# Low parts of nine weight tiles by an adding DMA, fewer convolution taps on TensorE, and another order in the first two tiles

## The diff under test

1. TensorE's taps go from 6 to 4 for each block. In each round its 12 products become 8, and DVE's 48 multiply-adds become 52; sixteen products move over the four rounds.
2. The low parts of tiles 3 to 11 are no longer made by DVE. ACT writes `w_lo = -w_raw`, rounded as `w_hi` is, and then `w_hi`; POOL's queue issues a DMA from `w_raw` to `w_lo` that adds, so that `w_lo = w_raw - w_hi`. `SPLIT_TAPS` is gone: DVE convolves without a break.
3. Tiles 3 to 10 go through `tile_lows_last`: the 32 products with `w_hi` first, then a wait for the added low part, then the 16 with `w_lo`. Tile 11 still waits for both parts ahead of it.
4. Chunks 16 to 47 are loaded by SP's queue, between the tiles, into a ring of five. POOL's queue holds the nine adding DMAs, and then chunks 48 and up as before.
5. In the first two tiles TensorE reads chunks earlier: 4 to 6 ahead of the first block, the later ones between blocks of tile 0. SP's queue has the first half of tile 1 behind chunk 7 and both second halves behind chunk 11. DVE makes the low part of tile 1's first half within group 1 in place of behind group 0, and that of tile 1's second half one group later.

```diff
-PE_TAPS = (6, 6, 6, 6)
-SPLIT_TAPS = ((8, 16), (8, 16), (8, 16), (8, 16))
+PE_TAPS = (4, 4, 4, 4)
...
+DMA_LOW = tuple(range(N_CONV + 3, N_CONV + 12))
...
+EARLY_RING = 5
...
-            engine.wait_ge(w_lo_done, n + 1)
+            if n in DMA_LOW:
+                engine.wait_ge(w_hi_done, n + 1)
+                engine.wait_ge(lo_added[n % 2], 16 * (DMA_LOW.index(n) // 2 + 1))
+            else:
+                engine.wait_ge(w_lo_done, n + 1 - len([i for i in DMA_LOW if i < n]))
...
-                if c == MOD_CHUNKS:
+                if c == 2 * MOD_CHUNKS:
                     first_half(1)
-                if c == 2 * MOD_CHUNKS:
+                if c == 3 * MOD_CHUNKS:
                     second_half(0)
                     second_half(1)
...
+            def load_chunk(c):
+                slot = (c - N_FIRST) % EARLY_RING
+                if c >= N_FIRST + EARLY_RING:
+                    sp.wait_ge(mod_read, c - EARLY_RING + 1)
+                else:
+                    sp.wait_ge(mods_ready, FIRST_GROUPS)
+                sp.dma_start(early_chunk[slot], mod_stream[c // MOD_CHUNKS, c % MOD_CHUNKS]).then_inc(chunk_in[slot], 16)
+            load(2)
+            load(3)
+            for c in range(N_FIRST, N_FIRST + EARLY_RING):
+                load_chunk(c)
+            for n in range(4, N_TILES):
+                load(n)
+                for c in range(N_FIRST, N_EARLY - EARLY_RING):
+                    if chunk_tile(c) == n - 2:
+                        load_chunk(c + EARLY_RING)
...
+            for i, n in enumerate(DMA_LOW):
+                pool.wait_ge(w_negated, i + 1)
+                pool.dma_start(w_lo[:, n % 2].bitcast(F32), w_raw[:, n % 2], accum_op=ALU.add).then_inc(lo_added[n % 2], 16)
...
+            def tile_lows_last(n, quarter):
+                bank, slot = out_bank(n), n % 2
+                high_done(pe, n)
+                steps = [(m, k) for m in range(2) for k in range(KB)]
+                for i, (m, k) in enumerate(steps):
+                    if i in (6, 12):
+                        quarter()
+                    c = slice(P * m, P * m + P)
+                    for part in (h_hi, h_lo):
+                        nc.tensor.matmul(ps[:, bank, m, :], w_hi[:, slot, k, c], part[:, k, :], start=k == 0 and part is h_hi, stop=False,
+                                         skip_group_check=True)
+                split_done(pe, n)
+                for i, (m, k) in enumerate(steps):
+                    if i == 4:
+                        quarter()
+                    c = slice(P * m, P * m + P)
+                    last = nc.tensor.matmul(ps[:, bank, m, :], w_lo[:, slot, k, c], h_hi[:, k, :], start=False, stop=k == KB - 1,
+                                            skip_group_check=True)
+                last.then_inc(tile_done, 1)
+                quarter(True)
...
+            first_mods(range(4))
+            mod_turn(0)
+            first_mods(range(4, 7))
+            for q in range(FIRST_GROUPS):
+                c = MOD_CHUNKS * (q + 1)
+                if q in (1, 2):
+                    first_mods(range(c, c + 2))
+                first_block(0, 2 * q)
+                if q < FIRST_GROUPS - 1:
+                    first_mods(range(c + (2 if q else 3), c + 4))
+                first_block(0, 2 * q + 1)
+                if q < FIRST_GROUPS - 1:
+                    mod_turn(q + 1)
                 for k in (2 * q, 2 * q + 1):
-                    pe.wait_ge(h_lo_ready, k + 1)
-                    for m in range(2):
-                        c = slice(P * m, P * m + P)
-                        three(ps[:, n, m, :], w_hi[:, n, k, c], w_lo[:, n, k, c], h_hi[:, k, :], h_lo[:, k, :], k == 0, k == KB - 1,
-                              tile_done if k == KB - 1 and m == 1 else None)
-                    if k % 2 == 0 and between is not None:
-                        between()
-            pe.wait_ge(csil_done, 2)
-            first_mods(0)
-            mod_turn(0)
-            for q in range(2):
-                first_tile(0, q)
-                first_mods(q + 1)
-                first_tile(1, q, lambda: mod_turn(q + 1))
-            first_tile(0, 2, lambda: first_mods(3))
-            mod_turn(3)
-            first_tile(1, 2)
-            for n in range(2):
-                first_tile(n, 3)
+                    first_block(1, k)
...
+                    if n in DMA_LOW:
+                        tile_lows_last(n, mod_quarter)
+                    else:
+                        tile(n, n % 2, h_hi, h_lo, third_ready, quarter=mod_quarter)
...
                 act.wait_ge(w_landed[slot], (n - slot) * 8 + 16)
+                if n in DMA_LOW:
+                    nc.scalar.activation(w_lo[:, slot], w_raw[:, slot], ACT.Copy, scale=-1.0).then_inc(w_negated, 1)
                 nc.scalar.activation(w_hi[:, slot], w_raw[:, slot], ACT.Copy).then_inc(w_hi_done, 1)
...
+                if q == 1:
+                    first_lo(1)
...
-                if q == 0:
-                    first_lo(1)
-                elif q == 1:
-                    second_lo(0, 0)
-                    second_lo(1, 1)
+                if q in (1, 2):
+                    second_lo(q - 1, q - 1)
...
-                if j == 0:
-                    split(n + 3, (n + 1) % 2)
                 dve.wait_ge(y_ready, 2 * j + 2)
-                t0 = 0
-                for tile, t1 in zip((n + 4, n + 5), SPLIT_TAPS[j]):
-                    convolve(j, t0, t1)
-                    done(tile - 2)
-                    split(tile, tile % 2)
-                    t0 = t1
-                convolve(j, t0, CONV_W - PE_TAPS[j])
+                convolve(j, 0, CONV_W - PE_TAPS[j])
```

More of the change, by code:

```diff
@@ L173, with chunk_tile @@
     _order = _order[1:] + _order[:1]
+def chunk_tile(chunk):
+    c, i = N_FIRST, FIRST_GROUPS
+    for n in range(2, N_CONV_OUT):
+        for q in range(4):
+            if c == MOD_CHUNKS * sum(MOD_SETS[i]):
+                i += 1
+                continue
+            taken = 2 if q == 3 and (c + 1) % MOD_CHUNKS else 1
+            if chunk in range(c, c + taken):
+                return n
+            c += taken
 def raw_slot(n):
     return RAW_SLOT[n]
+DMA_LOW = tuple(range(N_CONV + 3, N_CONV + 12))
 RAW_USE, RAW_BEFORE = [], []
@@ L292, in build_program @@
         mod_chunk = place("mod_chunk", v, CHUNK_RING * 2 * MOD_G, F32)[:, :].rearrange("p (s k c) -> p s k c", s=CHUNK_RING, k=2)
+        early_chunk = [mod_chunk[:, i] for i in range(CHUNK_RING)]
+        early_chunk += [place(f"early_chunk_{i}", var + (16 + 4 * i) * K, 2 * MOD_G, F32)[:, :].rearrange("p (k c) -> p k c", k=2)
+                        for i in range(2, 2 + EARLY_RING - CHUNK_RING)]
         csil = blocks(place("csil", v + 12 * K, KB * PAD_W, F32), PAD_W)
@@ L310, in build_program @@
         diag_at = (0, 2 * max(PE_TAPS[0], PE_TAPS[2]))
-        assert diag_at[1] + 2 * max(PE_TAPS[1], PE_TAPS[3]) <= 40
-        diag = blocks(place("diag", var + 12 * K, 40 * P, F32), P)
+        assert diag_at[1] + 2 * max(PE_TAPS[1], PE_TAPS[3]) <= 24
+        diag = blocks(place("diag", var + 12 * K, 24 * P, F32), P)
         PW = T + 2 * POOL_PAD
@@ L393, in build_program @@
         first_in = [sem(f"first_chunk_loaded_{i}") for i in range(FIRST_RING)]
-        chunk_in = [sem(f"mod_chunk_loaded_{i}") for i in range(CHUNK_RING)]
+        chunk_in = [sem(f"mod_chunk_loaded_{i}") for i in range(EARLY_RING)]
+        late_in = [sem(f"late_chunk_loaded_{i}") for i in range(CHUNK_RING)]
+        w_negated, lo_added = sem("w_negated"), [sem(f"w_lo_added_{i}") for i in range(2)]
         w_hi_done, w_lo_done = sem("w_hi_done"), sem("w_lo_done")
@@ L549, in _, with load @@
             sp.dma_start(own_const[:, :], own_in).then_inc(own_in_s, 16)
-            for n in range(2, N_TILES):
+            def load(n):
                 slot, floats = raw_slot(n), tile_floats(n)
@@ L564, in _ @@
             nc.gpsimd.memset(one_col[:, PAD_C:PAD_C + 1], 1.0).then_inc(one_col_done, 1)
-            pool.wait_ge(mods_ready, FIRST_GROUPS)
-            def load(c):
+            for i, n in enumerate(DMA_LOW):
+                pool.wait_ge(w_negated, i + 1)
+                pool.dma_start(w_lo[:, n % 2].bitcast(F32), w_raw[:, n % 2], accum_op=ALU.add).then_inc(lo_added[n % 2], 16)
+            for c in range(N_EARLY, N_CHUNKS):
                 slot = (c - N_FIRST) % CHUNK_RING
@@ L574, in load @@
                     pool.wait_ge(late_step, c - CHUNK_RING - N_EARLY + 1)
-                elif c >= N_FIRST + CHUNK_RING:
-                    pool.wait_ge(mod_read, c - CHUNK_RING + 1)
-                pool.dma_start(mod_chunk[:, slot], mod_stream[c // MOD_CHUNKS, c % MOD_CHUNKS]).then_inc(chunk_in[slot], 16)
-            for c in range(N_FIRST, N_CHUNKS):
-                load(c)
+                else:
+                    pool.wait_ge(mod_read, N_EARLY)
+                pool.dma_start(mod_chunk[:, slot], mod_stream[c // MOD_CHUNKS, c % MOD_CHUNKS]).then_inc(late_in[slot], 16)
```

(13 more changed lines are left out.)

16 lines of the change are left out of this document (11 added, 5 removed).

## What the kernel has to compute

```python
sh, sc, gt = jnp.split(s_lat @ w_mod[0] + b_mod[0], 3)   # the modulation: silu(c) by a wide matrix
h = _rms(x, norm_g[0]) * (1.0 + sc) + sh
a, b, g = jnp.split(h @ w_in, 3, axis=-1)                # 3 x 1024 columns
y = a * jax.nn.sigmoid(b)
y = conv(y, dw, width=31) + db                           # per channel, over the tokens
y = silu(layernorm(y, ln_g, ln_b)) * silu(g)
x = x + gt * (y @ w_out)
```

## Where the time went without the edit

| what | value |
|---|---|
| median of 3 runs | 879.43 us (878.13 to 880.15) |
| profiled execution, device time | 878.18 us |
| its span, slowest core (core 2) | 876.2 us (cores from 866.8) |
| PE busy | 809.5 us, 92% |
| DVE busy | 476.2 us, 54% |
| ACT busy | 253.1 us, 29% |
| data moved by DMA | 183.15 MB, mean 209 GB/s |

### Its profile

The page is one execution under the profiler, slowest core; times in us unless marked ns, Lnnn a source line. Parts: engine busy times, 40 slices in busy tenths (PEclk is TensorE's granted clock), DMA queues, the critical chain, the costliest instruction groups (busy, mean ns, idle before and its releaser), DMA issues.

```text
span 876.2 us, 11552 instructions; the slowest of 8 cores (866.8 to 876.2 us)
## 1 busy us (share of the span) xinstructions
PE 809.5 (92%) x4886; PEld 602.8 (69%) x4886; DVE 476.2 (54%) x673; ACT 253.1 (29%) x381; POOL 43.5 (5%) x87
## 2 busy tenths in 40 slices
PE   4799999999999999999999899999999999987665
PEld 1566565665667888787898679888877876654333
DVE  1549999998886788946669253533343202120001
ACT  4224312310383363423434132332230023021001
POOL 0001010100000100010000010000000000000000
PEclk9899999999999999999999999999999999989998
DMA  9967464634215616484482789774546749999994
GB/s 241 320 216 233 153 178 158 192 102 155 79 49 164 221 49 192 152 266 159 132 253 87 258 279 301 237 255 147 193 150 230 214 163 313 341 349 342 324 341 174
DMA packets 33315, 183.15 MB, mean 209 GB/s; under 512 B 3696, under 2 KB 3952, under 8 KB 18032
## 3 DMA queue, kind: packets, MB, share of 16 engines
q1 hardware_dynamic: 21312, 139.15, 49.1%
q0 software_dynamic: 11520, 41.95, 15.4%
q10 hardware_dynamic: 432, 1.31, 0.4%
HBM read 182.13 MB, written 0.26 MB: 208 GB/s over the span
## 4 chain that ended last, share of the span: by engine, by line
PE 69%; DMA 14%; DVE 9%; ACT 4%; issue 2%; SPq 1%; DVEq 0%; ACTq 0%
PE ps L587 14%; PE ps L589 13%; PE ps L588 13%; DMA w_raw<-w_stream 12%; PE ps L931 10%; PE at_ps L823 5%; PE at_ps L694 3%; DMA y_sb<-mod_stream 2%; PE at_ps L1065 2%; DVE y_sb L1765 1%; DVE mod_acc L1639 1%; PE at_ps L1000 1%; ACT w_hi L1161 1%; DVE w_lo L1564 1%; DVE h_lo L1691 1%
## 5 line engine op out<-in xcount | busy, mean ns | idle before, releaser
L587 PE MATMUL ps<-h_hi,w_hi 128*128 128x512 f32 (+1 forms) x544 | 214.5, 394 | 10.0 <-DVE h_lo L1597 5.6
L588 PE MATMUL ps<-h_lo,w_hi 128*128 128x512 f32 (+1 forms) x544 | 204.5, 376 | 0.0
L589 PE MATMUL ps<-h_hi,w_lo 128*128 128x512 f32 (+1 forms) x544 | 204.5, 376 | 0.0
L587 PEld LDWEIGHTS ps<-h_hi,w_hi 128*128 128x128 f32 x544 | 102.8, 189 | 43.5 <-issue 22.8
L1765 DVE SCALAR_TENSOR_TENSOR y_sb<-ypad,cols,y_sb 128x512 f32<-128x512 f32 x192 | 128.3, 747 | 0.0
L589 PEld LDWEIGHTS ps<-h_hi,w_lo 128*128 128x128 f32 x544 | 102.9, 189 | 19.1
L588 PEld LDWEIGHTS ps<-h_lo,w_hi 128*128 128x128 f32 x544 | 103.1, 189 | 18.1 <-issue 1.7
L931 PE MATMUL ps<-w_raw,h_own 128*64 128x256 f32 x736 | 90.1, 397 | 15.7 <-DMA w_raw<-w_stream 13.7
L931 PEld LDWEIGHTS ps<-w_raw,h_own 128*64 128x64 f32 x736 | 54.1, 142 | 46.2 <-issue 11.0
L1564 DVE TENSOR_TENSOR w_lo<-w_raw,w_hi 128x2048 fp32r<-128x2048 f32 x28 | 64.1, 2288 | 28.5 <-ACT w_hi L1161 28.5
L1427 ACT ACTIVATE y_copy<-ps 128x256 f32<-128x256 f32 x35 | 13.4, 384 | 203.2 <-PE ps L931 203.2
(11 more groups left out here) (239 smaller groups left out, 1049.4 us busy)
## 6 DMA issues: line engine op xcount, KB each, us to landing
w_raw<-w_stream SPq DMA_DIRECT2D x119, 1024.0 KB, 10.5
mod_chunk<-mod_stream POOLq DMA_DIRECT2D x80, 512.0 KB, 6.1
y_sb<-mod_stream SPq DMA_DIRECT2D x8, 512.0 KB, 17.0
gs_sb<-mod_stream SPq DMA_DIRECT2D x8, 512.0 KB, 15.6
w_raw<-w_stream SPq DMA_DIRECT2D x6, 512.0 KB, 22.2
x_sb<-x_t SPq DMA_DIRECT2D x4, 512.0 KB, 9.1
rope<-rope_in ACTq DMA_DIRECT2D x1, 512.0 KB, 8.0
decay<-decay_in ACTq DMA_DIRECT2D x1, 512.0 KB, 8.8
```

The lines of the kernel that those rows point to most:

```text
L587: nc.tensor.matmul(out_ap, a_hi, b_hi, start=start, stop=False, skip_group_check=True)
L588: nc.tensor.matmul(out_ap, a_hi, b_lo, start=False, stop=False, skip_group_check=True)
L589: last = nc.tensor.matmul(out_ap, a_lo, b_hi, start=False, stop=stop, skip_group_check=True)
```

## Expected

TensorE was taken as the limit in tiles 2 to 10, DVE ending within half a microsecond; 14.0 + 0.5 + 4.0 = 18.5 us off the profiled 878.18 gives 859.7, so a median of 861, range 855 to 870.

## Measured

New time over old: 0.9784, so faster.

The changed kernel takes 860.7 us (median of 5 runs, four of them from 859.0 to 861.1 and one at 895.9) where the kernel before took 880.2 us beside it. The ratio is 0.9784, with a 95% interval of 0.9767 to 0.9800: 19 us, 2.2% faster. The profiled execution took 861.06 us, 17.1 less than that of before.

A forecast was written before the change was run, and what follows sets the result against it.

The forecast's parts named there:

- Taps: Convolution rounds on TensorE: eight products in place of 12 save 3.5 us in each of four rounds, 14.0 us.
- VectorE's rounds: DVE in tiles 2 to 10: two splits out, four multiply-adds in, a round falls from 39.88 to 38.15 us.
- The 0.55 us of the last sums: End of tile 10: the time TensorE's last sums waited, 236.10 to 236.65, is gained as well.
- both engines had to get shorter: End of the convolution: TensorE and DVE end within half a microsecond, so a gain needs both shorter.
- ACT's extra work: Nine negations on ACT, 1.90 us each, fit its idle time; `w_hi` of tile 12 costs at most a few tenths.
- The adding DMA: Low parts of tiles 3 to 11: 8 us to landing, between 3.4 and 10.2, at no cost.
- the sentence on a landing of 20 us: Adding DMAs: if one took 20 us, tiles 3 and 11 would cost about 9 us together.
- Rival D: Tiles 2 to 10: DMA engines become the bound, 10.2 us for each adding DMA, 885 us; chance 0.10.
- The first two tiles: New order of loads and products: tile 1 ends near 61 instead of 64.8, 4 us gained, bounds 0 and 8.
- rival C: First two tiles give up to 8 us, earlier chunk steps keeping TensorE's clock up: 855 to 857 us; chance 0.07.
- After the stage: Behind tile 11: same queues and order, so the gain passes to the end undiminished.
- B: Convolution stage: DVE becomes the bound, or lows and loads come a little late, 865 to 870 us; chance 0.20.

The follow-up runs named there:

- e3: The changed kernel with six taps for each block on TensorE instead of four, adding DMAs and new order kept: ratio 0.9953.
- e4: The kernel before with four taps for each block on TensorE instead of six, low parts still made by VectorE: ratio 1.0077.
- e5: The changed kernel with tiles 3 to 10 awaiting both parts at their start, products in the old order: ratio 0.9831.
- e9: The changed kernel with each adding DMA cut in four, each part waiting on POOL's queue for the one before: ratio 0.9911.
- e1: The kernel before with only the new order of the first two tiles: 875.4 us, ratio 0.9954.
- e8: The changed kernel with two taps on TensorE in all rounds instead of four: 869.0 us, ratio 0.9891.

## Review

### Why the prediction was right, and where its steps missed

I forecast 861 us and a gain of 18.5 us; the median is 860.7, and the gain is 19 us by the ratio and 17.1 between the profiled executions.

**Taps, right.** I took 3.5 us a round; it was 10.57 - 7.14 = 3.43, 13.7 in four for 14.0.

**VectorE's rounds, right.** 38.12 us for 38.15. The slack at the taps of round 3 was 1.15 us for 1.0, and VectorE was done 2.4 us ahead of tile 10's end for 2.0. The 0.55 us of the last sums were gained as foretold: e3, where nothing else shortens the stretch, brought it from 177.25 to 176.7. That both engines had to get shorter is the step that e3 and e4 test hardest: the halves give 0.6 us and minus 6.4 to minus 8.8 us of the stretch, together they give 14.3.

**ACT's extra work, right.** The negations took 1.91 us each and held up nobody. Behind tile 10 ACT's `w_hi` of tile 12 now stands on the chain, as the prediction said it might; the tenths it may cost do not show in 14.3.

**The adding DMA, right in its cost, off in its size.** I took 8 us to landing, between 3.4 and 10.2; it was 7.6 to 13.1, 10.7 in the middle, above my upper bound. It still cost nothing, since the room was there. Tile 11's add was issued at 208.39 and its first product came at 223.65 on core 4: 15.3 us for the 14 that I gave (the 6.5 and 11 us in my working make 17.5 and not 18.4). From its issue to the first product with the added part, tile 3 had 18.1 us for 17 and tile 4 27.1 for 26. The order with the lows last gave tile 3 part of its room; e5 shows what it costs without, 1.3 to 6.0 us of the stretch.

What failed is the sentence on a landing of 20 us, tiles 3 and 11 alone and about 9 us. In e9 the adds land in 20 to 23 us and TensorE waits in tiles 5 and 7 as well. The reckoning took each tile by itself and left out that POOL's queue gives the adds out one after the other. In the change itself the queue waits for no landing, and this does not come into play.

**Its use of the DMA engines.** Rival D needed 9.4 us of all sixteen engines for one adding DMA. The share of the stage rose from 0.52 of 171.4 us to 0.78 of 157.4, which is 89 to 123 us; that makes 3.7 us for each of nine, as an estimate. The queue's own time gives about 5: POOL's queue q0 took 31.5% of the 158 us from 60 to 218, with three chunk loads in it. Either is about half of what D needed, or less. The Trainium skill's page DMA: Bandwidth & Descriptors (Anatomy of one DMA) gave 4.4 us to landing for this size by my estimate; the traces show more than twice that beside other traffic, and the measurement decides. How much of it is due to that traffic is not shown; the nine issues themselves took 0.85 to 1.02 us each.

**The first two tiles, right in the sum, wrong in the way.** I said 4.0. By e1's runs it is about 4, by the profiles 3.2 in the mean and from minus 1.4 to 5.1. Three steps of the working missed. The first product came at 28.4 (27.8 to 28.7 on the eight cores) and not at 29.7, since chunk 6 landed earlier than my count of 1.64 us a transfer put it. The stretch at the lower clock became shorter (products at 0.43 us until 30.3 only), where I had left it as it was: in 25.30 to 28.10 TensorE is now busy for 1.70 us with chunk steps, on core 3 for all 2.80, where the earlier trace rows have 0.00. And the turn near 44 was right on core 4 but as a wait with a second stretch at the lower clock behind it, which takes back there what the first two gave; I had the turn's delay in the sum, without the clock. On the other seven cores the turn came earlier than forecast, at 41.5 to 43.4. That the mean came out near 4 is in part luck: these misses have different signs. Of rival C there is this much: the lower level lasted for a shorter time on most cores (the clock from 28.10 to 33.60 us was 0.68 to 1.00 on the eight cores, from 0.50 to 0.72 before), without the 8 us that it put as the most.

**After the stage, right in the mean.** 17.5 us were gained at the squares and 17.8 in the mean span. On single cores the two differ by up to 7 us; why is not shown.

Of the rivals, B's numbers (865 to 870) are near what e5 and e9 came to (864 and 871), where the added parts come late for TensorE; its other half, VectorE as the bound, is e8. In the change itself neither occurs.

### What to carry to other kernels

When two engines end a stage within a microsecond of each other, price a change on both at once: each half alone gave here half a microsecond or a loss of 6 to 9 us, the two together 14.3 us. An engine that is taken off the chain has only that part of its idle time as a reserve that doesn't wait for the other engine anyway; measure it by overshooting once. Slow work that moves to a DMA is free as long as its reader comes later than it lands. Work out this room for each use: here only tile 3 needed the new order of products (1.2 to 4.2 us of waiting without it), the others had the room anyway. And count what stands behind it on the issuing queue.
